# Beginning three output projection sums inside each attention tail of a two-layer streaming encoder

**Trace summary.** One profiled execution on the slowest core, in us unless ns is written; L12 is line 12 of the kernel. 1 busy time (PEld: TensorE's weight loads), 2 busy tenths in 40 slices (PEclk: granted clock), 3 DMA queues, 4 the chain that ended last, 5 costly groups with the idle time before them and its releaser, 6 DMA issues.

```text
span 2999.1 us, 41955 instructions
## 1 busy us (share of the span) xinstructions
PE 2929.4 (98%) x16893; PEld 2713.9 (90%) x16893; DVE 1659.2 (55%) x2223; ACT 712.6 (24%) x1328; POOL 922.3 (31%) x396
## 2 busy tenths in 40 slices
PE   8999999989999999999999999998999999999998
PEld 8999999978999999999987888877899999999997
DVE  5777777766554444444465456555654444444446
ACT  4444444431111111111123334322111111111112
POOL 2111111220533333333235214213153333333324
PEclk9999999999999999999999999998999999999999
DMA  3111111131111111111022102103111111111102
GB/s 126 44 43 43 43 43 43 57 102 43 56 44 43 42 42 42 42 42 42 29 76 92 51 22 72 58 32 113 36 57 43 43 42 42 42 42 42 42 29 94
DMA packets 189917, 155.81 MB, mean 52 GB/s; under 512 B 7144, under 2 KB 173120, under 8 KB 189760
## 3 DMA queue, kind: packets, MB, share of 16 engines
q1 hardware_dynamic: 189836, 154.64, 16.5%
HBM read 135.34 MB, written 19.28 MB: 52 GB/s over the span
## 4 chain that ended last, share of the span: by engine, by line
PE 88%; DVE 5%; ACT 2%; issue 2%; DMA 1%; POOL 1%; SPq 0%; POOLq 0%; ACTq 0%; DVEq 0%
PE psum L714 27%; PE psum L716 26%; PE psum L715 26%; PE psum L917 4%; PE psum L901 1%; PE psum L738 1%; PE psum L824 1%; ACT h_c L1096 1%; PE psum L869 1%; DMA tm<-in_x_prompt 1%; ACT L1096 0%; PE psum L871 0%; DVE h_chain L1579 0%; ACT h_junk L1096 0%; DVE h_b L1425 0%
## 5 line engine op out<-in xcount | busy, mean ns | idle before, releaser
L648 POOL TENSOR_TENSOR ring_hi<-ring_raw,ones 128x1024 fp32r<-128x1024 f32 x181 | 394.5, 2180 | 1964.4 <-DMA ring_raw<-in_ffn_w_up 754.4
L714 PE MATMUL psum<-xt_hi,ring_hi 128*128 128x384 f32 (+1 forms) x2712 | 911.9, 336 | 10.2 <-DVE xt_lo L1365 4.6
L716 PE MATMUL psum<-xt_hi,ring_lo 128*128 128x384 f32 (+1 forms) x2712 | 909.2, 335 | 0.0
L715 PE MATMUL psum<-xt_lo,ring_hi 128*128 128x384 f32 (+1 forms) x2712 | 909.2, 335 | 0.0
L714 PEld LDWEIGHTS psum<-xt_hi,ring_hi 128*128 128x128 f32 (+1 forms) x2712 | 509.2, 188 | 21.7 <-DVE xt_lo L1365 5.3
L715 PEld LDWEIGHTS psum<-xt_lo,ring_hi 128*128 128x128 f32 (+1 forms) x2712 | 509.5, 188 | 2.7
L716 PEld LDWEIGHTS psum<-xt_hi,ring_lo 128*128 128x128 f32 (+1 forms) x2712 | 509.2, 188 | 1.9
L651 POOL TENSOR_TENSOR ring_lo<-ring_raw,ring_hi 128x1024 fp32r<-128x1024 f32 x181 | 463.7, 2562 | 14.2
L714 PE MATMUL psum<-ring_hi,xt_hi 128*128 128x256 f32 (+1 forms) x1152 | 401.5, 349 | 4.8 <-POOL ring_lo L651 4.8
L716 PE MATMUL psum<-ring_hi,xt_lo 128*128 128x256 f32 (+1 forms) x1152 | 390.7, 339 | 0.0
L715 PE MATMUL psum<-ring_lo,xt_hi 128*128 128x256 f32 (+1 forms) x1152 | 390.2, 339 | 0.0
(11 more groups left out here) (188 smaller groups left out, 3002.2 us busy)
## 6 DMA issues: line engine op xcount, KB each, us to landing
ring_raw<-in_ffn_w_up SPq DMA_DIRECT2D x88, 512.0 KB, 3.8
ring_raw<-in_ffn_w_down SPq DMA_DIRECT2D x44, 512.0 KB, 3.9
tm<-in_x_prompt SPq DMA_DIRECT2D x16, 512.0 KB, 6.8
ring_raw<-in_hgrn_w_in SPq DMA_DIRECT2D x16, 512.0 KB, 5.2
ring_raw<-in_hgrn_w_in SPq DMA_DIRECT2D x32, 256.0 KB, 3.8
ring_raw<-in_gla_w_in SPq DMA_DIRECT2D x32, 256.0 KB, 4.1
x_scratch<-tm SPq DMA_DIRECT2D x9, 512.0 KB, 2.6
tm<-x_scratch SPq DMA_DIRECT2D x9, 512.0 KB, 3.2
```

The source lines that it names most:

```text
L648: nc.gpsimd.tensor_tensor(ring_hi[slot][:, 0:width], ring_raw[slot][:, 0:width], ones[:, :].to_broadcast([P, width]), ALU.mult).then_inc(u ...
L714: nc.tensor.matmul(dst, w_hi, x_hi, start=start, stop=False)
L715: nc.tensor.matmul(dst, w_hi, x_lo, start=False, stop=False)
L716: return nc.tensor.matmul(dst, w_lo, x_hi, start=False, stop=stop)
```

**Timings so far.**

| what | before |
|---|---|
| median of 3 runs | 3002.45 us (3000.3 to 3004.29) |
| profiled execution | 3001.36 us, span 2999.1 us |
| TensorE busy | 2929.4 us (98%) |
| VectorE busy | 1659.2 us (55%) |
| ScalarE busy | 712.6 us (24%) |
| GpSimd busy | 922.3 us (31%) |
| mean granted TensorE clock | 0.989 |
| chain that ended last | TensorE 88%, VectorE 5%, ScalarE 2%, issue 2%, DMA 1%, GpSimd 1% |

**Computes.**

```python
# each mixer, for every head: recurrence over the tokens, starting from a carried state
def step(S, inp):
    ...
    S_new = (jnp.exp(b_last)[..., None] * S
             + jnp.einsum('bhsd,bhsv->bhdv', kc * jnp.exp(b_last[:, :, None, :] - b), vc))
    return S_new, o
...
gate = jax.nn.silu(g.astype(jnp.float32)).reshape(B, T, HEADS, DV)
o = (rms_norm(o, norm_g) * gate).astype(x.dtype).reshape(B, T, D_MODEL)
return o @ w_out, s_new.astype(s0.dtype)
...
# each layer
x = layer_norm(ALPHA * x + m, ln_mix_g[i], ln_mix_b[i])
f, c = conv_ffn(x, st_conv[i], ffn_w_up[i], ffn_conv_w[i], ffn_conv_b[i], ffn_w_down[i])
x = layer_norm(ALPHA * x + f, ln_ffn_g[i], ln_ffn_b[i])
```

**Patch.** The transposes of output tiles are made in halves of four columns of 128. For tiles 0 to 2 the first half (the first 4 heads of layer 0, the first 2 of layer 1) is transposed inside the tail, and the first half of the sum over k for output columns 0 to 511 runs there too, into banks 0 to 2, at three places of TensorE's order. The last head's gate and RMS scale are done for tiles 0 to 2 ahead of the other six. The new stream states come after the outputs, all of them in layer 0 and six of eight in layer 1. The sums are taken in a new order: (tile 0, 1, 2; columns 0 to 511), (tile 0, 1, 2; columns 512 to 1,023), then tile by tile. The last output weight unit is fetched once the outputs are gated, no more once they are scaled; in layer 1 the first two output units go to ring slots 0 and 1 and are fetched before the last value projection ends. The residual tiles 0 and 1 are asked for before the stream states are stored, and the layer norm rows after that store has landed. ScalarE's square root of a head is moved ahead of the last value copy, in all heads, and its table is loaded early in the tails.

```diff
-O_AHEAD = [[2, 3], []] + [[_t + 2] for _t in range(2, NT - 2)] + [[], []]
-W_ORDER = [("o", 0), ("o", 1)]
-for _t in range(NT):
-    W_ORDER += [("o", _x) for _x in O_AHEAD[_t]] + ([("n", _t - 1)] if _t >= 1 else [])
-W_ORDER.append(("n", NT - 1))
+
+
+EARLY = 3
+SUMS = [(_t, 0) for _t in range(EARLY)] + [(_t, 1) for _t in range(EARLY)] + [(_t, _h) for _t in range(EARLY, NT) for _h in range(2)]
+AFTER = [[] for _ in SUMS]
+AFTER[1], AFTER[2] = [("o", 3)], [("o", 4)]
+AFTER[4], AFTER[5] = [("n", 0)], [("n", 1)]
+for _t in range(EARLY, NT):
+    if _t + 2 < NT:
+        AFTER[2 * _t] = [("o", _t + 2)]
+    AFTER[2 * _t + 1] = [("n", _t - 1)]
+W_ORDER = [("o", _t, _hf) for _hf in range(2) for _t in range(EARLY)]
+W_ORDER += [(_kind, _t, _hf) for _after in AFTER for _kind, _t in _after for _hf in range(2)]
+W_ORDER += [("n", NT - 1, 0), ("n", NT - 1, 1)]
...
+        def w_bank(layer, job):
+            n = job - JOB_O[layer]
+            return bank[n] if n < EARLY else bank[6 + n % 2] if n < 2 * EARLY else bank[4 + n % 2]
+
+        def sum_bank(x):
+
+            return bank[x] if x < EARLY else bank[6 + x % 2]
...
+        def state_banks(n, last_):
+
+
+            return (6, 5, 3, 4) if n == "g" and last_ else (5, 6, 3, 4)
+
+        def out_bank(n, last_, jb):
+            return 7 - jb % 2 if n == "g" and last_ else 6 + jb % 2
...
+                prompt_state_out(K, heads - 1)
                 sp.wait_ge(S["o_pe"].sem, S["o_pe"].at(heads, 0))
                 for u in range(4, 7):
-                    out_unit(w, u)
-                sp.wait_ge(S["final"].sem, S["final"].at(heads, 0))
-                out_unit(w, 7)
-
-            def residual_in(layer, src):
-
-                for t in range(NT):
-                    sp.wait_ge(tj_done, w_job(layer, "o", t) + 2)
+                    out_unit(w, u, layer)
+                sp.wait_ge(S["gated_o"].sem, S["gated_o"].at(heads, 0))
+                sp.wait_ge(S["squares"].sem, S["squares"].at(heads, 0))
+                out_unit(w, 7, layer)
...
             def before_ffn(K, layer, src):
 
                 S = SIG[K["n"]]
-                if layer == 1:
-                    up_units(layer, 0, False, (0,))
+                residual_in(layer, src, range(2))
+                streams_out(K, K["heads"] - 1)
+                residual_in(layer, src, range(2, EARLY))
                 for name in ("state_out", "stream_out"):
                     sp.wait_ge(S[name].sem, S[name].at(K["heads"], 0))
                 lnrows(layer, "mix", ln_att)
+                if layer == 1:
+                    up_units(layer, 0, False, (0,))
                 ffn_rows(layer)
-                residual_in(layer, src)
+                residual_in(layer, src, range(EARLY, NT))
...
+            def out_sum(layer, x, ks, before=None):
+
+                t, half = SUMS[x]
+                for k in ks:
+                    if before:
+                        before(k)
+                    s, c = W_SLOTS[layer][4 * half + k // 2], (k % 2) * 512
+                    last = mm3(sum_bank(x)[:, :], xt_hi[:, k, t * P:(t + 1) * P], xt_lo[:, k, t * P:(t + 1) * P],
+                               ring_hi[s][:, c:c + 512], ring_lo[s][:, c:c + 512], k == 0, k == KD - 1)
+                return last
+
+            def out_early(layer, unit0, t):
+
+                pe.wait_ge(unit_split, unit0 + 2)
+                pe.wait_ge(tj_lo, w_job(layer, "o", t, 0) + 1)
+                out_sum(layer, t, range(4))
...
+                    if last_:
+                        layer, unit0 = (0, U_WH) if n == "h" else (1, U_WG)
+                        wait("final", K["heads"] // 2, 0)
+                        for t in range(EARLY):
+                            transpose_half(layer, "o", t, 0)
...
+                if last_ and n == "g":
+                    out_early(layer, unit0, 0)
...
+                if last_ and n == "h":
+                    out_early(layer, unit0, 0)
...
+                if last_:
+                    out_early(layer, unit0, 1)
+                    pe.wait_ge(tail_final, layer + 1)
+                    wait("o_add", p, S["o_add"].per)
+                    for t in range(2):
+                        transpose_half(layer, "o", t, 1)
+                    out_early(layer, unit0, 2)
+                    transpose_half(layer, "o", 2, 1)
...
-                pe.wait_ge(S["final"].sem, S["final"].at(heads, 0))
-                for t in range(2):
-                    transpose_tile(t, w_job(layer, "o", t))
-                for t in range(NT):
-                    for half in range(2):
-                        n = (layer * NT + t) * 2 + half
-                        if t == 0:
-                            pe.wait_ge(unit_split, unit0 + 4 * (half + 1))
-                        if half == 0:
-                            pe.wait_ge(tj_lo, w_job(layer, "o", t) + 2)
-                        if n >= 2:
-                            pe.wait_ge(w_added, n - 1)
-                        for k in range(KD):
-                            s, c = W_SLOTS[4 * half + k // 2], (k % 2) * 512
-                            last = mm3(bank[6 + half][:, :], xt_hi[:, k, t * P:(t + 1) * P], xt_lo[:, k, t * P:(t + 1) * P],
-                                       ring_hi[s][:, c:c + 512], ring_lo[s][:, c:c + 512], k == 0, k == KD - 1)
-                        last.then_inc(w_done, 1)
-                        for x in O_AHEAD[t] if half == 0 else ():
-                            transpose_tile(x, w_job(layer, "o", x))
-                        if half == 1 and t >= 1:
-                            pe.wait_ge(ln_done, 2 * layer * NT + t)
-                            transpose_tile(t - 1, w_job(layer, "n", t - 1))
+                for x, (t, half) in enumerate(SUMS):
+
+                    def unit_ready(k):
+                        if k % 2 == 0:
+                            pe.wait_ge(unit_split, unit0 + 4 * half + k // 2 + 1)
+
+                    if half == 0:
+                        pe.wait_ge(tj_lo, w_job(layer, "o", t, 1) + 1)
+                    if x >= EARLY + 2:
+                        pe.wait_ge(w_added, layer * 2 * NT + x - 1)
+                    out_sum(layer, x, range(4 if x < EARLY else 0, KD), unit_ready if t == 0 else None).then_inc(w_done, 1)
+                    for kind, y in AFTER[x]:
+                        if kind == "n":
+                            pe.wait_ge(ln_done, 2 * layer * NT + y + 1)
+                        elif y == EARLY:
+                            pe.wait_ge(S["final"].sem, S["final"].at(heads, 0))
+                            pe.wait_ge(S["s0new"].sem, S["s0new"].at(heads, 0))
+                        for hf in range(2):
+                            transpose_half(layer, kind, y, hf)
...
+                def rms_early():
+
+                    wait("squares", i - 1, EARLY + 1)
+                    activate(tile["rms"][:, 0:EARLY], tile["ss"][:, 0:EARLY], ACT.Sqrt, scale=1.0 / dv, bias=eps_rms[:, :]
+                             ).then_inc(tail_rms, 1)
...
+                    unused = 0 if n == "h" else 1
+                    activate(sqrt_junk[:, unused:unused + 1], eps_rms[:, :], ACT.Sqrt)
...
+                    if t == NT - 1 and not first:
+                        rms()
                     take_vg(t)
-                if not first:
-                    rms()
...
+            def last_outputs(K, p):
+
+                n, dv = K["n"], K["dv"]
+                S, tile = SIG[n], att[n]
+                layer = 0 if n == "h" else 1
+                g = tm[:, :, bass.ds(p * dv, dv)]
+                stream_values(K, p)
+                stream_outputs(K, p)
+                rest_half(layer, "o", 0, 0)
+                chain_states(K, p, True)
+                new_streams(K, p, True, range(STREAMS_FIRST[n]))
+                for t in range(1, EARLY):
+                    rest_half(layer, "o", t, 0)
+                gate(K, p)
+
+                def apply_gate_early():
+                    dve.wait_ge(S["gated"].sem, S["gated"].at(p, S["gated"].per))
+                    dve.wait_ge(S["o_add"].sem, S["o_add"].at(p, 1 + -(-EARLY * dv // 512)))
+                    V.tensor_tensor(g[:, 0:EARLY, :], g[:, 0:EARLY, :], tile["v"][:, 0:EARLY, :], ALU.mult).then_inc(tail_gated, 1)
+
+                def apply_rms_early():
+                    dve.wait_ge(tail_rms, layer + 1)
+                    V.reciprocal(tile["rstd"][:, 0:EARLY], tile["rms"][:, 0:EARLY]).then_inc(tail_rstd, 1)
+                    dve.wait_ge(tail_gated, layer + 1)
+                    dve.wait_ge(tail_rstd, layer + 1)
+                    V.tensor_tensor(g[:, 0:EARLY, :], g[:, 0:EARLY, :],
+                                    tile["rstd"][:, 0:EARLY].unsqueeze(2).to_broadcast([P, EARLY, dv]), ALU.mult).then_inc(tail_final, 1)
+
+                if n == "h":
+                    take_o(K, p, True, (0,))
+                    apply_gate_early()
+                    take_o(K, p, True, (1,))
+                    apply_gate(K, p, EARLY)
```

(107 more changed lines are left out.)

180 lines of the change are left out of this document (114 added, 66 removed).

**Forecast.** The prediction took TensorE to set the time except in the two tails, where it waits for VectorE. Of about 34 us lost there, 12 to 14 us stay and about 21 us are gained: 2981 us, range 2971 to 2990.

**Outcome.** The edit saved 1.1% of the run time.

The kernel after takes 2972.27 us (median of 4 runs, 2970.35 to 2972.83) where the kernel before, timed in turn with it, takes 3003.37 us (median of 4): 31.1 us less, a ratio of 0.9894 (95% interval 0.9882 to 0.9905).

A forecast was written before the change was run, and what follows sets the result against it.

The forecast's parts named there:

- TensorE's idle time would shrink: Both tails: TensorE idles 11.8 us in layer 0 and 14.1 us in layer 1; the longest gaps should go.
- 12 to 14 us of loss: Both tails: the part of about 34 us lost that the change was expected to keep.
- the starts of the tails: Outputs still follow the state chain and, in layer 1, wait for banks: some 2 us in layer 0, 4 us in layer 1.
- the waits for the first normalized tiles: Tiles 0 and 1 normalized one sum behind TensorE instead of two: about 2 us a layer; layer 1 adds late rows, 2 to 4 us.
- the slow clock would go with the gaps: Both tails: clock falls to 0.75 and 0.69, transposes run at half speed, costing 3 and 5 us; this should go.
- the three half sums would fill holes of 2.8 us each: Both tails: three half sums of 12 matmuls, 2.8 us apiece, fill TensorE's holes while VectorE works.
- tiles scaled ahead would end the wait sooner: Both tails: early tiles need a third of the gate and scale work; one wait for scaled tiles was 6.6 us.
- the layer norm rows would come late in layer 1: Layer 1: the rows wait for the 1 MB store of the streams, 2 to 4 us allowed.
- The prediction's way to a slower kernel: Late layer norm rows and early sums starved for split weights cost over 15 us a layer: about 3010 us; slower, chance 0.03.
- the sum left out the head loop: Sum over the two tails only: about 34 us lost, 12 to 14 us kept, about 21 us gained.

**Why the prediction was right in its direction and range, and where it missed.**

The measured 2972.27 us lie 1.3 us above the lower bound of the forecast range: the direction and the mechanism came true, and the gain, 31.1 us, was half as large again as the 21 us that were forecast.

**Main cause.** TensorE stood idle or ran slowly in the two tails because it waited for VectorE; the change gives it three half sums to do there and makes VectorE's queue ahead of the awaited tiles shorter. By the traces the tails give 10.5 and 16.8 us of the gain; without the half sums the kernel was 12.5 us slower. With three parts undone together (the half sums, the early gate and scale of three tiles, the stream states after the outputs) the kernel was 18.8 us slower. A further 5.1 us come from a part that the prediction did not look at: GpSimd's first splits of output weights no longer run beside the last head of layer 0, where they slowed VectorE.

**That TensorE's idle time would shrink: right, and the total sized well, in part by luck.** The prediction found 25.9 us of idle time in the tails and let 12 to 14 us of loss stay. Idle time fell by 14.5 us, and 11.4 us are left. Its parts did not all come out: the starts of the tails keep 0.9 and 2.8 us where 2 and 4 were allowed, a wait of 2.4 us for the scaled tiles stays in layer 0 where none was counted, and the waits for the first normalized tiles are 1.2 and 4.0 us where 2 us and 4 to 6 us were allowed.

**That the slow clock would go with the gaps: right, and sized well.** It allowed 3 + 5 us. TensorE's busy time in the two stretches fell by 3.3 and 9.5 us, and 3.9 of the 9.5 us are another thing (the next point), which leaves 3.3 and 5.6 us. Before, the granted clock was 0.75 and 0.69 in the windows behind the longest waits, and in the first 4.7 and 9.0 us of them it was 0.50, the 1.2 GHz level. After, it is 1.00 over layer 0's tail, the 2.4 GHz level. In layer 1 it is 0.99 on average: behind the one wait of 1.99 us that is left among the outputs it is 0.54 for 3.4 us. By the Trainium skill, page "TensorE: Matmul & The Clock Gate", section "Part 1: The HAM clock gate", a slow array is the resting state and activity releases it; the trace agrees in this, with 1.97 us for 8 transposes behind 6.60 us of idle time and 1.04 us behind none.

**A term that the sum lacked: a wait inside a group that counts as busy, 3.9 us in layer 1.** The 8 matmuls of the stream states took 5.02 us before and take 1.14 us after. Before, each bank's pair of them had to wait for a part of the state chain; now a half sum stands ahead of them and the chain is done when they begin. Most of the difference is that wait and not the clock, which was 0.85 over the group. Reading the group's length against its 8 matmuls would have shown it.

**That the three half sums would fill holes of 2.8 us each, 17 us in all: right in layer 0, less in layer 1.** With the half sums alone taken out the kernel was 12.5 us slower. By the traces the tail of layer 0 was 10.1 us longer, of the 10.5 us that it had gained, and that of layer 1 only 2.6 us, where the half sums also delay VectorE's outputs, so that its scale of tiles 0 to 2 ends 34.1 us after the last pair score with them and 30.6 us without.

**That tiles scaled ahead would end the wait sooner: right.** With all tiles scaled at once again the kernel was 6.8 us slower, and with the stream states computed ahead of the outputs again 3.1 us, which the medians alone don't show and the longer tails do (2.2 and 5.0 us). Undone one by one the three parts cost 22.4 us, undone together 18.8 us. In layer 0 the traces say 17.7 us one by one and 11.6 us together, so there the parts share one hole.

**That the layer norm rows would come late in layer 1, for 2 to 4 us: a wait of that size came, but not from them, and that is luck.** TensorE waits 4.0 us there for the first two normalized tiles, 2.8 us more than in layer 0, yet VectorE has its rows in time. The timeline of VectorE after, tile 0 and then tile 1:

```profile
2044.04 2.50 DVE L1515 SCALAR_TENSOR_TENSOR tm<-tm,moments,ln_att 128x1024 f32<-128x1024 f32 x1
2046.66 2.72 DVE L1519 SCALAR_TENSOR_TENSOR tm<-tm,inv_std,ln_att 128x1024 f32<-128x1024 f32 x1
...
2054.53 1.27 DVE L1515 SCALAR_TENSOR_TENSOR tm<-tm,moments,ln_att 128x1024 f32<-128x1024 f32 x1
2055.90 1.28 DVE L1519 SCALAR_TENSOR_TENSOR tm<-tm,inv_std,ln_att 128x1024 f32<-128x1024 f32 x1
```

The same operations take twice as long on tile 0, while GpSimd splits the first weights of the MLP (2041.1 to 2051.6 us). With the half sums taken out VectorE comes there at 2060.0 us, behind the splits, and takes 1.26 and 1.28 us. So part of what the half sums win in layer 1 seems to be lost again behind them; that was not run alone. The prediction's way to a slower kernel did not come: besides the rows being in time, no wait of TensorE in either tail was for split weights.

**The step that failed: the sum left out the head loop.** It counted all of the gain in the tails. But the change also makes GpSimd hold the splits of the output weights until the last head's scores are through. With this wait of GpSimd alone put into the kernel before, the head loop of layer 0 fell from 520.6 to 515.3 us and the time by 9.7 us (interval 6.0 to 13.2 us). With it alone taken out of the changed kernel the loop took 521.3 us. By the traces the gain is 14.5 us of idle time, 12.8 us of busy time in the tails and 5.1 us in the loop, less 4.0 us at the start and between the tails, where executions scatter by as much, 28.4 us in all, where 21 us were forecast; the medians differ by 31.1 us.

**What stays open.** With the three parts undone together the tail of layer 1 is still 7.2 us shorter than before. 5.9 us of it lie behind the first transposes of scaled tiles, where one wait of 2.62 us for a late residual is gone and the granted clock is 0.84 instead of 0.69 over 18 us; this is read from the traces only. The wait of GpSimd alone gave 9.7 us by the medians and 5.3 us in the loop; where the rest comes from is not known. And the medians show 2.7 us more gain of the whole change than the two profiled executions.

**What to carry to other kernels.**

When one engine bounds a kernel and has holes in one stage, look for work of the next stage whose operands are ready already: here half of a sum over k needed only the heads that were long done. Cut the last producer's work so that the few tiles which are awaited come first. And before sizing a change, list every wait that it adds on engines off the path: a side engine that starts its preparation early can slow the engine on the path, so holding it back until the path has passed may be worth as much as new overlap.

**What the runs showed of the hardware.**

VectorE's operations on two operands in SBUF became much longer beside GpSimd's: 128x512 took 2.83 us instead of 0.69 us, 128x1024 took 2.91 us instead of 1.22 us, and it came back (2.82 and 2.91 us) when GpSimd's wait was taken out. GpSimd's own subtractions took 2.67 and 3.25 us there; after, the first of the two took 2.38 us and the second 3.40 us, again beside work of VectorE. The Trainium skill says on its page "SBUF — State Buffer", section "Who interferes with whom", that a VectorE instruction with two SBUF inputs contends with a GpSimd instruction that reads SBUF, and that the port pair which they share is an exclusive lock. The trace agrees: the excess of 2.1 and 1.7 us is about the length of one GpSimd operation (1.90 to 3.25 us), and VectorE's additions with one operand in PSUM kept their 0.69 us beside GpSimd's splits.

TensorE's granted clock fell to its lower level behind some gaps and came back later: it was 0.50 in the first 9.0 us behind the wait of 6.60 us and 0.54 for 3.4 us behind one of 1.99 us in layer 1, but it stayed at 1.00 behind one of 2.37 us in layer 0. So a gap can cost more than its length: with all tiles scaled at once again, 2.8 and 2.3 us more of idle time came with 2.6 and 3.1 us more of busy time for the same work.

Moving a square root by one place took VectorE's wait for it from 12.3 us to nothing and left the time at a ratio of 1.0 (0.9991 to 1.001): its wait for TensorE's transposes grew from 22.5 to 38.6 us instead.
